# Interleaving the output projection, layer norm and transposes of one 512-token stage with the key, value and query products of the next

## The chip, the cores and the metric

The kernel runs on all eight cores of one Trainium2 chip, each core with its own 2048 prompt tokens and 16 of the 128 sample sequences. No core waits for another. The metric is device time in microseconds (us) of the slowest core; three runs of the kernel before gave a median of 1798.86 us (1798.74 to 1804.01).

## The reference, cut to what matters

One decoder layer: two token mixers side by side (windowed attention and a gated linear recurrence), merged by gates, an output projection, a layer norm, then a gated feed-forward network with a short convolution, and a second layer norm.

```python
qa, ka, va, hq, hf, hi, hg, ga, gb = split_columns(x @ w_in_l)
o_attn, attn_state = attn_fn(...qa, ka, va...)
o_hg, hg_state = hgrn_fn(q, k, v, log_f)          # from hq, hf, hi
o_hg = rms_norm(o_hg, norm_g_l) * silu(hg)
merged = sigmoid(ga) * o_attn + sigmoid(gb) * o_hg
x = layer_norm(DEEPNORM_ALPHA * x + merged @ w_out_l, ln1_g_l, ln1_b_l)
ffn_out, conv_state = conv_ffn(x, ...)            # up products, conv, gelu, down products
x = layer_norm(DEEPNORM_ALPHA * x + ffn_out, ln2_g_l, ln2_b_l)
```

The model width is 1024, the feed-forward width 2816. The change touches what lies between `merged` and the first up product of `conv_ffn`.

## The kernel before

A core works through five stages. Stage 0 holds a halo of the prompt and the sample tokens; stages 1 to 4 hold 512 prompt tokens each, as four rows j = 0 to 3 of 128 tokens. `step_order` writes out by hand one list, `ORDER`, of steps (stage, name, indices). Every engine walks this one list and takes from it the steps that are its own, strictly in this order, so moving a step in the list moves its matmuls on TensorE, its evacuation on ScalarE (ACT), its arithmetic on VectorE (DVE), its weight loads and token loads on SyncE's queue (SP) and its few operations on GpSimd (POOL) all at once.

A stage goes: `mixers` (dense products of gates, woven with attention and recurrence), `merge` (output projection and first layer norm, woven with the keys, values and queries of the next stage), `up` (44 up products with conv and gelu) and `down` (down products, woven with the forget-gate products of the next stage).

The steps that matter here, with the engines that take part:

- `gb, half, j`: a gate product. TensorE 8 matmuls of 128x512, ACT a tanh from PSUM into `sb_tg` (L960), DVE one operation into the gate tile `sp_gt` (L1184).
- `mrg j`: DVE only. Three operations on 128x1024 (L1284, L1286, L1290) that merge both mixers of row j into `sb_mb`; there are two such buffers, and row j waits for the transposes of row j-2 (`tr_m`).
- `mtr j`: TensorE transposes the merged row (8 transposes, L814) into PSUM, ACT copies the result to `mT` in `sp_kb` (L1037).
- `wo j half`: TensorE multiplies row j of `mT` by one half of the output weights (8 matmuls). It waits first for the copy of `mtr j`. DVE adds the residual from `xtok` (a part of `sb_xe`) into `sp_x` (L1296). `xtok` has one buffer per row, which holds one half at a time: at `wo j 0` SP queues the load of the second half (`load_tokens`), which waits until DVE has used the first (`res1`).
- `ln1 j`: DVE statistics, mean and two scaling operations (L1112 to L1122); in between ACT computes the reciprocal root (L1043, L1045).
- `xb j`: ACT rounds the row to bf16 in the single buffer `sb_xb` (L1052). `xtr j`: TensorE transposes it (L827), ACT copies it to `x1T` in `sp_ke` (L1057). After the transposes of the last row TensorE waits at once for that copy.
- `kd i`, `kv j`, `q i` of the next stage: 8 matmuls each on TensorE and one evacuation on ACT (L918, L940, L945). They depend on nothing of the present stage's merge. Ahead of the first `kd`, ACT copies the halo of keys and values (L1097, L1098).
- `unit u`: the weights of a unit (1 MB in bf16) are needed from here. There are three weight buffers; at unit number i SP queues the load of unit i+2, which waits for the last product with unit i-1 (L1499, L1508). The load for the values unit (`U_KV`) so stands at the step `unit U_KD` and waits for `wo 3 0`; everything that SP has after it waits too.

PSUM banks go round in rings: `wo`, `kd`, `kv`, `q` and the gates share three banks, and a fill waits until the bank of three fills before is released: by ACT's evacuation for `kd`, `kv`, `q` and the gates, by DVE's residual (`res1`) for `wo`. Transposes and mixers use three other banks.

For stages 1 to 3 the list before has, for the first half, `mrg 0, mtr 0, mrg 1, wo 0 0, kd 0, mtr 1, mrg 2, wo 1 0, kd 1, mtr 2, ...`, and for the second `wo 0 1, ln1 0, kv 0, wo 1 1, ln1 1, kv 1, xb 0, xtr 0, wo 2 1, ln1 2, kv 2, xb 1, xtr 1, wo 3 1, ...`, then the eight `q` and the last `xtr`. Stage 4 has no next stage, so its transposes and output products stand alone.

Of the kernel before, what the change touches and what calls it, by code (L numbers as in the profile page):

```python
# [25 lines left out]
U_F, U_KD, U_KV, U_Q, U_HI, U_HG, U_GB, U_GA, U_O, U_UP, U_DN = 0, 4, 5, 6, 8, 10, 12, 14, 16, 18, 29  # L26
# [35 lines left out]
def step_order():  # L62
# [6 lines left out]
    def put(st, *steps):  # L69
        o.extend((st, s) for s in steps)  # L70

    def rows(st):
        return [0, 1, 2, 3] if st else [3, 4]
# [13 lines left out]
    def keys(st):  # L87
        return [("unit", U_KD)], [("kd", i) for i in range(4)], [("unit", U_KV)] + [("kvm",)] * (st == 0), [("kv", j) for j in (range(4) if st else (2, 3, 4))]

    def queries(half):  # L90
        return [("unit", U_Q + half)], [("q", 4 * half + i) for i in range(4)]
# [24 lines left out]
    def mixers(st):  # L116
        dense = []
        for half in range(2):
            dense += [[("unit", U_HI + half)] * (n == 0) + [("hi", half, j)] for n, j in enumerate(range(4 if st else 5))]
        for kind, u, half in (("ga", U_GA, 0), ("ga", U_GA, 1), ("hg", U_HG, 0), ("gb", U_GB, 0), ("hg", U_HG, 1), ("gb", U_GB, 1)):  # L120
            dense += [[("unit", u + half)] * (n == 0) + [(kind, half, j)] for n, j in enumerate(rows(st))]
        items = [(j, k) for j in (range(4) if st else (3,)) for k in range(4)]
        back = []
        for n, (j, k) in enumerate(items):
            back.append([("meta", j)] * (k == 0) + [("sc", j, k)] + ([("av",) + items[n - 1]] if n else []))
        if st:
            heads = [s for m in range(4) for s in ([("hga", m)], [("hgo", m), ("hgu", m)])]
            rest = back[8:] + [[("av",) + items[-1]]]
            back = back[:8] + [s for pair in zip(heads, rest) for s in pair] + rest[len(heads):]
            for n in range(4):  # L130
                back[n].append(("ket", 4 + n))
        else:
            back += [[("av",) + items[-1], ("hgu", 0)]] + [[("satt", n)] for n in range(4)]
            back = [[("ket", h)] for h in range(4, 8)] + [[] for _ in range(4)] + back + [[("hgu", 1)], [("hgu", 2)], [("str",), ("hga", 3)]]
            back += [[] for _ in range(len(dense) - len(back))] + [[("hgo", 3), ("hgu", 3), ("hga", 4)]]
            back += [[("sb", b)] for b in range(16)] + [[("hgo", 4)]]
        if st == 2:
            put(0, ("ln2", 4))
        for n in range(max(len(dense), len(back))):
            if st > 1 and n % 4 == 0 and n < 16:  # L140
                put(st - 1, ("ln2", n // 4))
            if n < len(dense):
                put(st, *dense[n])
            if n < len(back):
                put(st, *back[n])

    def merge(st, nxt):

        r = rows(st)
        ku, kd, vu, kv = keys(nxt) if nxt else ([], [], [], [])  # L150
        put(st, ("unit", U_O), ("mrg", r[0]), ("mtr", r[0]))
        for n, j in enumerate(r):
            if n + 1 < len(r):
                put(st, ("mrg", r[n + 1]))
            put(st, ("wo", j, 0))
            if nxt:
                put(nxt, *(ku if n == 0 else []), kd[n])
            if n + 1 < len(r):
                put(st, ("mtr", r[n + 1]))
        put(st, ("unit", U_O + 1))  # L160
        for n, j in enumerate(r):
            put(st, ("wo", j, 1), ("ln1", j))
            if nxt:
                put(nxt, *(vu if n == 0 else []), kv[n])
            if n:
                put(st, ("xb", r[n - 1]), ("xtr", r[n - 1]))
        for half in range(2):
            if nxt:
                u, q = queries(half)
                put(nxt, *u, *q)  # L170
            if half == 0:
                put(st, ("xb", r[-1]))
        put(st, ("xtr", r[-1]))

    def first_merge():

# [52 lines left out]

    begin(0)  # L230
    mixers(0)
    first_merge()
    begin(1)
    for st in range(1, NST):
        nxt = st + 1 if st + 1 < NST else 0
        mixers(st)
        merge(st, nxt)
        up(st)
        down(st, nxt)
    put(NST - 1, *[("ln2", j) for j in range(4)])  # L240
    return o


ORDER = step_order()
UNITS = [(st, s[1]) for st, s in ORDER if s[0] == "unit"]
SLOT = {su: i % NWB for i, su in enumerate(UNITS)}
# [1482 lines left out]
```

## Time and profile before

| | us |
|---|---|
| median of three runs | 1798.86 |
| the profiled execution | 1798.94 |
| its span, slowest core (core 1) | 1797.9 |
| spans of the eight cores | 1782.5 to 1797.9 |
| TensorE busy on core 1 | 1434.3 (80%) |
| VectorE busy | 963.7 (54%) |
| ScalarE busy | 747.8 (42%) |
| GpSimd busy | 197.8 (11%) |
| mean granted TensorE clock | 0.891 |

Engines are PE (TensorE matmul), PEld (its weight load), DVE, ACT, POOL and SP; times are from the start of the span. The granted clock is a share of 2.4 GHz. In a timeline a row merges instructions of one kind; the bracket is the time that the engine stood idle before it and what it waited for. Where no bracket stands, the row follows the one before on its engine.

### The profile page before, as it was taken

To read this page: it belongs to the slowest core of one execution; us is meant where nothing else is said; L and a number is where in the kernel's file an instruction comes from. 1 tells how busy PE (TensorE), PEld (TensorE's weight loads), DVE (VectorE), ACT (ScalarE), POOL (GpSimd) and SP (SyncE) were. 2 spreads that over 40 slices of the span, in tenths; PEclk is the share of its full clock that TensorE was granted. 3 is DMA by queue.
4 is the path that set the end of the run, shared out by engine and by line. 5 is a ranking of instruction groups with operands and counts; after the bars stand their busy time and mean duration, and the time that the engine had idled before them with its cause. 6 is when DMAs were issued, how large, how long until landed. Compare 5 with 4: busy or idle time off the path is not lost.

```text
span 1797.9 us, 27414 instructions; the slowest of 8 cores (1782.5 to 1797.9 us)
## 1 busy us (share of the span) xinstructions
PE 1434.3 (80%) x8636; PEld 711.6 (40%) x8636; DVE 963.7 (54%) x1941; ACT 747.8 (42%) x1334; POOL 197.8 (11%) x255
## 2 busy tenths in 40 slices
PE   4556983467897799997886999889779998875994
PEld 3233653223443355443443444344334443432442
DVE  1342146554355468655565475656547666564744
ACT  2343122244463366433643554355245444633530
POOL 1120100011111000121110001212000021210001
PEclk9788575698899999998989999999999998996997
DMA  9899639989952433784232343373324442331342
GB/s 175 187 224 213 135 89 263 186 211 164 164 118 100 152 126 124 180 210 123 95 120 107 129 162 141 104 207 106 140 100 164 145 149 82 111 125 59 141 152 83
DMA packets 65437, 259.21 MB, mean 144 GB/s; under 512 B 8226, under 2 KB 29858, under 8 KB 41586
## 3 DMA queue, kind: packets, MB, share of 16 engines
q1 hardware_dynamic: 52482, 211.36, 34.2%
q0 software_dynamic: 12816, 46.11, 17.9%
q8 instruction: 74, 1.21, 0.3%
q14 instruction: 65, 0.53, 0.1%
HBM read 258.57 MB, written 60.45 MB: 177 GB/s over the span
## 4 chain that ended last, share of the span: by engine, by line
PE 64%; DMA 10%; DVE 10%; ACT 7%; issue 7%; POOL 1%; DVEq 0%; ACTq 0%; SPq 0%; POOLq 0%
PE pb L535 28%; PE pb L542 19%; PE pb L852 5%; DMA sb_wbuf<-W 2%; PE pb L579 2%; DMA ss_xmT<-xmT 2%; PE pb L581 2%; DVE sb_stat L1112 2%; DVE sp_gt L1164 1%; PE pb L552 1%; DMA ss_kTc<-s 1%; DMA metakv<-sb_kv 1%; DMA Wb<-sb_wbuf 1%; DMA sb_xe<-xstok 1%; PE pb L680 1%
## 5 line engine op out<-in xcount | busy, mean ns | idle before, releaser
L535 PE MATMUL pb<-sp_ke,sb_wbuf 128*128 128x512 bf16 x1408 | 313.6, 381 | 4.5 <-ACT sp_ke L1057 4.5
L535 PEld LDWEIGHTS pb<-sp_ke,sb_wbuf 128*128 128x128 bf16 x1408 | 136.2, 98 | 161.7 <-issue 7.8
L542 PE MATMUL pb<-sb_wbuf,sb_xTb 128*128 128x512 bf16 x576 | 149.7, 411 | 8.2 <-ACT sb_v_st L940 4.6
L542 PE MATMUL pb<-sb_wbuf,sp_xTb 128*128 128x512 bf16 x576 | 147.8, 407 | 5.2 <-DMA sb_wbuf<-Wb 5.2
L960 ACT ACTIVATE sb_tg<-pb 128x512 f32<-128x512 f32 x108 | 64.1, 593 | 173.1 <-PE pb L542 172.6
L535 PE MATMUL pb<-sb_xTb,sb_wbuf 128*128 128x512 bf16 x448 | 106.4, 399 | 16.7 <-DMA sb_xTb<-xT 10.6
L1202 DVE TENSOR_TENSOR sb_xe<-sb_xe,sb_masks 128x512 bf16<-128x512 bf16 x136 | 59.4, 454 | 102.3 <-ACT sb_xe L989 99.7
L1074 ACT ACTIVATE sp_rg<-pb 128x512 f32<-128x512 f32 x88 | 52.6, 598 | 128.2 <-PE pb L535 128.2
L535 PE MATMUL pb<-sp_xTb,sb_wbuf 128*128 128x512 bf16 x448 | 101.9, 387 | 0.0
L852 PE MATMUL pb<-sb_wbuf,sb_xe 128*128 128x512 bf16 x448 | 98.3, 379 | 0.0
L542 PE MATMUL pb<-sb_wbuf,sp_kb 128*128 128x512 bf16 x256 | 75.3, 448 | 22.8 <-ACT sp_kb L1037 22.8
L542 PEld LDWEIGHTS pb<-sb_wbuf,sb_xTb 128*128 128x128 bf16 x576 | 56.0, 104 | 76.7 <-issue 26.6
L535 PE MATMUL pb<-ss_xTw,sb_wbuf 128*128 128x256 bf16 (+1 forms) x288 | 44.9, 322 | 50.1 <-DMA sb_wbuf<-W 34.1
L1329 DVE SCALAR_TENSOR_TENSOR sp_rg<-sp_rg,sb_cw 128x512 f32<-128x512 f32 (+1 forms) x110 | 73.9, 672 | 19.7 <-ACT sp_rg L1077 17.7
L542 PEld LDWEIGHTS pb<-sb_wbuf,sp_xTb 128*128 128x128 bf16 x576 | 55.5, 103 | 71.3 <-issue 19.7
L1331 DVE SCALAR_TENSOR_TENSOR sp_rg<-sp_rg,sb_cw 128x512 f32<-128x512 f32 (+1 forms) x110 | 73.8, 671 | 11.5
L989 ACT ACTIVATE sb_xe<-pb 128x512 bf16<-128x512 f32 x136 | 73.3, 593 | 10.7 <-PE pb L552 10.7
L1446 POOL CAST sp_bufA<-sp_gt 128x512 bf16<-128x512 f32 x32 | 26.8, 837 | 460.9 <-DVE sp_gt L1154 460.9
L535 PEld LDWEIGHTS pb<-sb_xTb,sb_wbuf 128*128 128x128 bf16 x448 | 45.4, 102 | 75.5 <-issue 29.0
L542 PE MATMUL pb<-sb_wbuf,ss_xTw 128*128 128x512 bf16 x200 | 55.6, 433 | 19.1 <-DMA sb_wbuf<-W 18.5
L1077 ACT ACTIVATE sp_rg<-pb,sb_cb,sb_cw 128x512 f32<-128x512 f32 x88 | 68.0, 773 | 0.0
L579 PE MATMUL pb<-sb_v_st,sb_xe 128*128 128x65 bf16 x272 | 55.9, 206 | 14.7 <-DVE sb_xe L1202 14.5
(261 smaller groups left out, 2443.8 us busy)
## 6 DMA issues: line engine op xcount, KB each, us to landing
sb_wbuf<-Wb SPq DMA_DIRECT2D x134, 1024.0 KB, 5.6
sb_wbuf<-W POOLq DMA_DIRECT2D x24, 1024.0 KB, 13.9
Wb<-sb_wbuf SPq DMA_DIRECT2D x24, 1024.0 KB, 11.6
Wb<-W POOLq DMA_DIRECT2D x11, 1024.0 KB, 13.0
sb_xe<-xtok SPq DMA_DIRECT2D x34, 256.0 KB, 5.7
y<-sp_x SPq DMA_DIRECT2D x16, 512.0 KB, 3.0
ss_s0f<-s SPq DMA_DIRECT2D x8, 512.0 KB, 5.2
ss_kTc<-s SPq DMA_DIRECT2D x8, 512.0 KB, 5.2
```

The source lines that it names most:

```text
L535: ins = pe.matmul(pb[b][:, 0:n], lhsT=w[:, k, c4 * 128:(c4 + 1) * 128], rhs=rhs(k), start=(k == 0), stop=(k == 7))
L542: ins = pe.matmul(pb[b][0:m, :], lhsT=lhs(k), rhs=w[:, k, :], start=(k == 0), stop=(k == 7))
L579: pe.matmul(o, lhsT=e[:, h2, c2 * 128:c2 * 128 + 128], rhs=v_st[:, j + 1, k, :], start=True, stop=False)
L581: ins = pe.matmul(o, lhsT=em[ks, h2, c2 * 128:c2 * 128 + 128], rhs=vm[ks, c2, :], start=False, stop=True)
L852: ins = pe.matmul(pb[b][:, :], lhsT=t["hT"][m][:, jr:jr + 128], rhs=w[U_DN + 3 * chh + kg][:, kq, :], start=(m == 0), stop=(m == NFF - 1))
L960: act.activation(out=tg[n % 2][:], in_=pb[bank(kind, st, half, j)][:, :], func=AF.Tanh, scale=0.5).then_inc(*G["tg"].up(st, kind, half, j))
L989: act.activation(out=eT[n % 3][:, h2, :], in_=pb[bank("sc", st, j, k, h2)][:, :], func=AF.Exp).then_inc(*G["eT"].up(st, j, k, h2))
L1074: act.activation(out=t["uc"][m % 2][:, 2:514], in_=pb[b][:, :], func=AF.Copy).then_inc(*G["uc"].up(st, m))
L1077: act.activation(out=t["ct"][m % 2][:], in_=pb[b][:, :], func=AF.Identity, scale=cw[:, m, 2:3], bias=cb[:, m:m + 1]).then_inc(*G["ct"].up( ...
L1202: ins = dve.tensor_tensor(out=e, in0=e, in1=masks[:, mi:mi + 2, :].unsqueeze(2).broadcast_to([128, 2, 2, 128]), op=ALU.mult)
L1329: dve.scalar_tensor_tensor(out=co, in0=u1, scalar=cw[:, m, 1:2], in1=co, op0=ALU.mult, op1=ALU.add).then_inc(*G["conv1"].up(st, m))
L1331: dve.scalar_tensor_tensor(out=co, in0=u0, scalar=cw[:, m, 0:1], in1=co, op0=ALU.mult, op1=ALU.add).then_inc(*G["conv"].up(st, m))
```

## The change

It alters only `step_order`. The steps `mrg 0` and `mrg 1` of stages 1 to 4 move from `merge` into `mixers`, behind the second and the fourth of the last four gate products (`gb 1 1`, `gb 1 3`). In stages 1 to 3 each `kd` moves ahead of the `wo j 0` of its round, so that it stands between `mtr j` and `wo j 0`, and with the first of them `unit U_KD`. `xb 0` to `xb 2` move ahead of the next `ln1`, and the transposes `xtr` of stages 1 to 3 move back: `xtr 0` behind `wo 2 1`, `xtr 1` behind the first query product, `xtr 2` behind the fourth, `xtr 3` ahead of the last. In stage 4 the order on TensorE stays the same. Stage 0 is untouched.

```diff
--- before.py
+++ after.py
@@ -143,34 +143,45 @@
                 put(st, *dense[n])
             if n < len(back):
                 put(st, *back[n])
+            if st and n in (29, 31):
+                put(st, ("mrg", (n - 29) // 2))
 
     def merge(st, nxt):
 
-        r = rows(st)
-        ku, kd, vu, kv = keys(nxt) if nxt else ([], [], [], [])
-        put(st, ("unit", U_O), ("mrg", r[0]), ("mtr", r[0]))
-        for n, j in enumerate(r):
-            if n + 1 < len(r):
-                put(st, ("mrg", r[n + 1]))
-            put(st, ("wo", j, 0))
-            if nxt:
-                put(nxt, *(ku if n == 0 else []), kd[n])
-            if n + 1 < len(r):
-                put(st, ("mtr", r[n + 1]))
-        put(st, ("unit", U_O + 1))
-        for n, j in enumerate(r):
-            put(st, ("wo", j, 1), ("ln1", j))
-            if nxt:
-                put(nxt, *(vu if n == 0 else []), kv[n])
-            if n:
-                put(st, ("xb", r[n - 1]), ("xtr", r[n - 1]))
-        for half in range(2):
-            if nxt:
-                u, q = queries(half)
-                put(nxt, *u, *q)
-            if half == 0:
-                put(st, ("xb", r[-1]))
-        put(st, ("xtr", r[-1]))
+        if not nxt:
+            put(st, ("unit", U_O), ("mtr", 0))
+            for j in range(4):
+                if j < 2:
+                    put(st, ("mrg", j + 2))
+                put(st, ("wo", j, 0), *([("mtr", j + 1)] if j < 3 else []))
+            put(st, ("unit", U_O + 1))
+            for j in range(4):
+                put(st, ("wo", j, 1), *([("xb", j - 1)] if j else []), ("ln1", j), *([("xtr", j - 1)] if j else []))
+            put(st, ("xb", 3), ("xtr", 3))
+            return
+        ku, kd, vu, kv = keys(nxt)
+        put(st, ("unit", U_O), ("mtr", 0))
+        put(nxt, *ku)
+        for j in range(4):
+            put(nxt, kd[j])
+            if j < 2:
+                put(st, ("mrg", j + 2))
+            put(st, ("wo", j, 0), *([("mtr", j + 1)] if j < 3 else []))
+        put(st, ("unit", U_O + 1), ("wo", 0, 1), ("ln1", 0))
+        put(nxt, *vu, kv[0])
+        put(st, ("wo", 1, 1), ("xb", 0), ("ln1", 1))
+        put(nxt, kv[1])
+        put(st, ("wo", 2, 1), ("xtr", 0), ("xb", 1), ("ln1", 2))
+        put(nxt, kv[2])
+        put(st, ("wo", 3, 1), ("xb", 2), ("ln1", 3))
+        (u0, q0), (u1, q1) = queries(0), queries(1)
+        put(nxt, kv[3], *u0, q0[0])
+        put(st, ("xtr", 1))
+        put(nxt, *q0[1:])
+        put(st, ("xtr", 2), ("xb", 3))
+        put(nxt, *u1, *q1[0:3])
+        put(st, ("xtr", 3))
+        put(nxt, q1[3])
 
     def first_merge():
```

## Rows read from the trace of the kernel before

**Rows 1.** Page, chain that ended last: share of the span by engine.
```profile
PE 64%; DMA 10%; DVE 10%; ACT 7%; issue 7%; POOL 1%; DVEq 0%; ACTq 0%; SPq 0%; POOLq 0%
```
**Rows 2.** Stretch table, up phase of stage 2: length, busy by engine, granted clock, DMA.
```profile
1003.80:1080.00 76.20, 76.19 (x354) 34.54 (x355) 52.84 (x109) 40.44 (x67) 0.00 (x0) 1.00 0.41 149
```
**Rows 3.** Timeline of PE, stage 1: start, us, what, idle before it.
```profile
545.94 12.26 PE L542 MATMUL pb<-sb_wbuf,sb_xTb 128*128 128x512 bf16 x56
563.69 1.01 PE L814 MATMUL pb<-sb_ident,sb_mb 128*128 128x128 bf16 x8 [5.49 <-DVE sb_mb L1290]
566.07 3.57 PE L542 MATMUL pb<-sb_wbuf,sp_kb 128*128 128x512 bf16 x8 [1.37 <-ACT sp_kb L1037]
...
571.49 0.61 PE L814 MATMUL pb<-sb_ident,sb_mb 128*128 128x128 bf16 x8
573.57 1.89 PE L542 MATMUL pb<-sb_wbuf,sp_kb 128*128 128x512 bf16 x8 [1.47 <-ACT sp_kb L1037]
...
584.62 1.89 PE L542 MATMUL pb<-sb_wbuf,sp_kb 128*128 128x512 bf16 x8 [1.47 <-ACT sp_kb L1037]
...
593.45 3.08 PE L542 MATMUL pb<-sb_wbuf,sp_xTb 128*128 128x512 bf16 x8 [3.49 <-DMA sb_wbuf<-Wb]
...
603.35 0.61 PE L827 MATMUL pb<-sb_ident,sb_xb 128*128 128x128 bf16 x8 [2.87 <-ACT sb_xb L1052]
...
635.38 0.61 PE L535 MATMUL pb<-sp_gt,sb_wbuf 128*128 128x130 bf16 x8 [1.62 <-ACT sp_ke L1057]
```
**Rows 4.** Timeline of DVE, stage 1: gates, merge, layer norm.
```profile
555.67 0.69 DVE L1184 SCALAR_TENSOR_TENSOR sp_gt<-sb_tg,sp_gt 128x512 bf16<-128x512 f32 x1 [0.87 <-ACT sb_tg L960]
...
559.73 1.22 DVE L1284 TENSOR_TENSOR sp_rg<-sp_rg,sp_gt 128x1024 f32<-128x1024 bf16 x1
...
563.65 1.23 DVE L1284 TENSOR_TENSOR sp_rg<-sp_rg,sp_gt 128x1024 f32<-128x1024 bf16 x1
...
590.07 0.69 DVE L1296 SCALAR_TENSOR_TENSOR sp_x<-sb_xe,pb 128x512 f32<-128x512 f32 x1 [2.76 <-PE pb L542]
...
594.53 1.28 DVE L1122 SCALAR_TENSOR_TENSOR sp_x<-sp_x,sb_rs,sb_lnp 128x1024 f32<-128x1024 f32 x1 [0.68 <-ACT sb_rs L1045]
598.87 0.69 DVE L1296 SCALAR_TENSOR_TENSOR sp_x<-sb_xe,pb 128x512 f32<-128x512 f32 x1 [3.05 <-PE pb L542]
...
602.82 1.28 DVE L1122 SCALAR_TENSOR_TENSOR sp_x<-sp_x,sb_rs,sb_lnp 128x1024 f32<-128x1024 f32 x1 [0.17 <-DVE sp_x L1116]
```
**Rows 5.** Timeline of PE, stages 2 and 4.
```profile
917.34 12.26 PE L542 MATMUL pb<-sb_wbuf,sp_xTb 128*128 128x512 bf16 x56
...
963.51 1.89 PE L542 MATMUL pb<-sb_wbuf,sb_xTb 128*128 128x512 bf16 x8 [1.64 <-DMA sb_wbuf<-Wb]
...
1003.81 6.42 PE L535 MATMUL pb<-sp_ke,sb_wbuf 128*128 128x512 bf16 x29 [1.52 <-ACT sp_ke L1057]
...
1586.76 12.26 PE L542 MATMUL pb<-sb_wbuf,sp_xTb 128*128 128x512 bf16 x56
...
1658.15 42.15 PE L535 MATMUL pb<-sp_ke,sb_wbuf 128*128 128x512 bf16 x185 [1.48 <-ACT sp_ke L1057]
```
**Rows 6.** Timeline of SP's queue, stage 1: DMA issues.
```profile
570.51 0.33 SPq L1520 DMA_DIRECT2D sb_xe<-xtok  x1
586.59 0.33 SPq L1508 DMA_DIRECT2D sb_wbuf<-Wb  x1
587.03 1.62 SPq L1520 DMA_DIRECT2D sb_xe<-xtok  x3
```
**Rows 7.** DMA issues, 957 to 972 us (KB each, median us to landing); landing of sb_xe.
```profile
sb_xe<-xtok SPq DMA_DIRECT2D x3, 256.0 KB, 6.0
...
DMA to landing us min/median/max: 2.3/5.7/18.9
```
**Rows 8.** Timeline of ACT, stage 1: rounding of row 0.
```profile
602.16 1.05 ACT L1052 ACTIVATE sb_xb<-sp_x 128x1024 bf16<-128x1024 f32 x1
```
**Rows 9.** Timeline of DVE, stage 4: the residual that opens the norm of row 0.
```profile
1625.81 0.69 DVE L1296 SCALAR_TENSOR_TENSOR sp_x<-sb_xe,pb 128x512 f32<-128x512 f32 x1 [1.03 <-PE pb L542]
```

## Prediction, made before the changed kernel ran

> **What bounds the kernel now.** I read the chain of waits first: 64% of the span is TensorE, and DMA, DVE and ACT share the rest [rows 1]. Then the table of stretches tells where TensorE lacks work. An up phase is full: 76.19 of 76.20 us busy, at granted clock 1.00, the 2.4 GHz level [rows 2]. Nothing can be won there by a new order. The stretch between the last gate product and the first up product is another matter, and the timeline of PE says why. In stage 1 the gates end at 545.94 + 12.26 = 558.2 and the first up product starts at 635.4: 77.2 us [rows 3]. The work in it is 24 groups of 8 matmuls (8 `wo`, 4 `kd`, 4 `kv`, 8 `q`) at 1.73 us from start to start (12.26 us for the seven groups of the last gates) and 8 groups of transposes at 0.45, together 45 us [rows 3]. So 32 us are idle or at the lower clock. Stage 2 takes 929.6 to 1003.8, 74.2 us [rows 5]; stage 3 repeats it within 0.1; stage 4, with only its own 8 products, takes 1599.0 to 1658.15, 59.1 us [rows 5]. The idle pieces have five names: 5.49 us for the first merge on DVE; 1.4 to 1.5 us ahead of each `wo j 0` for ACT's copy of the transposes; the load of the values unit; about 2.9 us ahead of each of three `xtr` for `xb`; and 1.6 us for the last copy [rows 3]. The first one also costs clock: after it the first product took 3.57 instead of 1.89 us [rows 3].
>
> **Part one: merges among the gates, key products as cover.** I lay out the new order with durations of stage 1 and call the end of the gate products 0. A merge takes DVE 3.92 us (559.73 to 563.65), a gate operation 0.6, a residual 0.65 [rows 4]. DVE has done the gate of `gb 1 1` at 556.3, that is -1.9 [rows 4]. It then runs `mrg 0` to 2.0, the two remaining gates to 3.2 (each is delayed by up to 3 us; behind it stands only `mrg 1`, and the bank of a gate product is released by ACT, so TensorE does not feel it), `mrg 1` to 7.1, `mrg 2` to 11.0, a residual to 11.7, `mrg 3` to 15.6, a residual to 16.2. TensorE: `mtr 0` at 2.15 instead of 5.49, `kd 0` to 4.3 (from transposes to a product that needs them are 2.08 us [rows 3], now filled by `kd`), `wo 0 0` to 6.1, `mtr 1` when `mrg 1` is there at 7.25, `kd 1`, `wo 1 0` to 11.15, `mtr 2`, `kd 2` (its bank is the one of `wo 0 0`, released at 11.7), `wo 2 0` to 15.2, `mtr 3` at 15.75, `kd 3` once the residual of row 1 frees its bank at 16.2, `wo 3 0` to 19.8. Before, `wo 3 0` ended at 584.62 + 1.73 - 558.2 = 28.15 [rows 3]. Gain 8.3 us in stage 1; now DVE is what ends last there, not TensorE. In stages 2 and 3 the same subtraction gives 8.9 and 8.1. `kd 3` now lies inside this half as well.
>
> The keys unit is needed at 2.6 instead of 11.2. Its load waits for the last `hg` product, four groups before the end (-6.9), and the value load's 5.3 to 6.9 us (below) puts its landing between -1.6 and 0: no new wait, by 2.6 us.
>
> **Part two: a wait that the change moves.** With `unit U_KD` ahead of `wo 0 0`, the load of the values unit comes ahead of the token load of row 0 in SP's queue, and that load waits for `wo 3 0`. Before, this token load was issued at 570.51, 16 us ahead of the values load at 586.59, and only the three of rows 1 to 3 stood behind it [rows 6]. Now all four stand behind. The residual of `wo 0 1`, and with it the whole layer norm of row 0, waits for those tokens. Call the end of `wo 3 0` T. The values weights land at T + 5.3 (stage 2: `kd 3`, `wo 0 1` and 1.64 us idle) or T + 6.9 (stage 1: 586.6 to 593.45) [rows 3, 5, 6]. Between T and `kv 0` two groups lay before and only one lies now, so this idle grows by 1.73 us. No trace shows the token load of row 0 so placed. The nearest rows are the three that did follow the values load, with a median landing of 6.0 us [rows 7]; bounds are the 2.3 and 18.9 us of all loads into this tile [rows 7]. I take 6.0 plus 0.45 for the issue: the residual of row 0 starts at T + 6.5 (stage 1: T + 8), against 590.07 - 586.35 = 3.7 before [rows 3, 4].
>
> **Part three: layer norm and the moved transposes.** Before, rows went round in a circle: `wo j` of the next row waited behind `xtr` on TensorE, `xtr` for `xb`, `xb` for DVE, and DVE for `wo`. DVE stood idle about 3 us a row [rows 4]. After, `wo 2 1` no longer waits for `xtr 0`, so DVE runs its rows back to back: 5.74 us for the first (590.07 to 595.81, with a wait for ACT) and 5.23 for each other (598.87 to 604.10) [rows 4]. The residual of row 3 ends at T + 6.5 + 5.74 + 2 x 5.23 + 0.7 = T + 23.4. It frees the bank of the second query product. The third one's bank is freed by the values' evacuation, which stands in ACT's queue behind the root of row 3 and goes through at about T + 26.3 (statistics, root and evacuation behind the residual). From there TensorE has no more waits: two `q` and a transpose (3.9), three `q` (5.2), the last transpose with its copy (2.2, as 633.14 to 635.38 before), one `q` (1.7): T + 39.3. The last transposes can run: row 3 is normed at T + 6.5 + 5.74 + 15.7 = T + 27.9, rounded 1.05 us later [rows 8]. `q 7` does not cover the last copy, since the wait stands directly behind the transposes.
>
> First up product at 19.8 + 39.3 = 59.1 in stages 2 and 3 instead of 74.2, and 60.6 in stage 1 instead of 77.2: gains of 15.1, 15.1 and 16.6.
>
> **Stage 4.** The merge half has no `kd`, but DVE was late there too. By the same DVE times `wo 3 0` starts at about 17.9 and the residual of `wo 0 1` at 21.5, against 1625.81 - 1599.0 = 26.8 [rows 9]: 5.3. With rests at the lower clock as before I take 4.7. From this residual to the up product were 32.3 us [rows 5, 9]; with `xb` ahead of the next `ln1`, `xtr 0` comes a row earlier and DVE runs packed: 5.74 + 15.7 + rounding 1.2 + transposes and copy at the lower clock 2.6 = 25.3, plus 0.3 twice for a `wo` that comes late. Gain 6.4, together 11.
>
> **Sum and what pays it back.** 16.6 + 15.1 + 15.1 + 11 = 58 us off a profiled execution of 1798.94, which lies 0.1 above the median: **1741 us**. Behind the stretch comes the up phase, where TensorE is full; its first units are loaded when `kv 3` and `q 3` are done, 19 and 16 us ahead of need in the new order, so nothing there takes the gain back. A reordering adds no instruction.
>
> At the dense end the Trainium skill (TensorE: Matmul & The Clock Gate, Part 1) speaks against the change. What the row shows: 76 us of unbroken matmuls, with all eight cores at the same work, were granted 1.00 [rows 2]. The page says that three or more cores of a die in dense matmuls draw the die to 13/16 of the clock. By this trace it does not hold here.
>
> **Rivals.** (A) The token load lands late, because it follows 1 MB of weights on every core: residual of row 0 at T + 12 to T + 15 instead of 6.5. Each us of it moves three stages: 1758 to 1767. For it: the 18.9 us maximum; against it: the median of 6.0 right behind the same weights [rows 7]. (B) TensorE runs more of the stretch at the lower clock level, after its new pauses (TensorE waits up to 5 us for the values weights). A group there costs 1.7 us more (3.57 against 1.89 [rows 3]); six of the 24 groups so make 10 us a stage, of which about half lies in waits for DVE: 1756. Against it stands the 1.00 of [rows 2], and that a group right after a wait of 1.4 us ran at full clock [rows 3]. By the page's 13/16 the 45 us of a stretch would cost some 10 us as well, an estimate from that page. (C) Only the merge half gains (8.4 x 3 + 4.7 = 30), because ACT, which now takes `xb` ahead of the root of the next row and of the values' evacuation, keeps banks of the ring and TensorE goes in the old circle: 1769. (D) The tokens land early (2.3 us) and both halves gain more: 4 us in each of three stages less: 1729. (E) The other side, by one mechanism: the token load in SP's queue. Stage 2 breaks even when 19.8 + 32.8 + x is 74.2, x = 21.6 us after T; to be slower by 6 us in all, x has to reach 27 in each of three stages, to pay for stage 4 as well: 1805. The longest landing seen is 18.9 [rows 7]. (F) That the order doesn't act: the same list drives every engine, so it must; only if DVE were the end of all of it already, which its 3 us rests deny [rows 4]: 1798.
>
> **How the numbers follow.** Forecast 0.66 (1741, by itself 1732 to 1752), A 0.10, B 0.06, C 0.08, D 0.05, E 0.03, F 0.02. The range takes in D and the near part of A and B: 1728 to 1760 leaves out C, E, F and the far part of A and B, about 0.2. This kernel's measurement tells 0.3% (5.4 us) from no change. Faster by more: 0.95, within: 0.02, slower: 0.03.
>
> **What would show it.** In the profile after: idle before the first `mtr` 2 us instead of 5.5; no rests of 1.4 us ahead of `wo j 0` in stages 1 to 3; DVE without rests between the four merges; a longer wait of `kv 0` for weights (3.4 us in stages 2 and 3, 5 in stage 1); a new wait of DVE's residual L1296 for `xtok` in the trace; the three `xtr` waits gone; stretches of 59 to 61 us in stages 1 to 3 and 48 in stage 4. I would be wrong if that token wait is over 10 us, or if the granted clock of the up phase falls.

## The result and the profile after

The changed kernel is faster: the ratio of its executions to those of the kernel before is 0.9697, 95% interval 0.9662 to 0.9732; beside the later experiments it was timed again and gave 0.9654 (0.9630 to 0.9678). On a median of 1801.43 us before, 0.9697 is 54.6 us (48 to 61). The profiled execution took 1740.14 us, against 1798.94 before. The median of four, 1751.08 us, takes in an execution of 1911.83 us in which one die was granted a lower clock, as happens to the kernel before too, and the ratios leave such executions out. Forecast were 1741 us and 1728 to 1760.

| | before | after |
|---|---|---|
| profiled execution, us | 1798.94 | 1740.14 |
| its span, slowest core | 1797.9 (core 1) | 1739.1 (core 3) |
| mean of the eight spans | 1791.3 | 1731.7 |
| stretch of stage 1 / 2 / 3 / 4 | 75.1 / 74.0 / 75.7 / 59.9 | 58.2 / 58.7 / 58.3 / 48.1 |

A stretch is the time from the end of the last gate product (the row of 12.26 us for its seven groups) to the start of the first up product on PE; each is a median over the eight cores. The four fell by 61.4 us together and the mean span by 59.6. In these two kernels they vary by under 3.5 us from core to core, while the end of stage 1's gates lies anywhere from 543 to 562 us. So I judge the experiments by their stretches.

The section on the change leaves one thing out, which its diff shows: `mrg 2` and `mrg 3` come one round earlier as well, in stages 1 to 4. `mrg 2` stood behind `wo 0 0` in the list and now stands ahead of it, so DVE no longer has the residual of `wo 0 0` to wait for before it merges row 2; the same holds for `mrg 3` and `wo 1 0`. The experiments on the merges need this.

The page of the kernel after, its head and its chain of work (answers to [rows 1]), then the table of stretches of stage 2 on core 3 (columns as in [rows 2]): the merge half, the second half, the up phase.

```profile
span 1739.1 us, 27414 instructions; the slowest of 8 cores (1717.9 to 1739.1 us)
...
PE 62%; DMA 13%; DVE 11%; issue 7%; ACT 5%; POOL 1%; DVEq 0%; ACTq 0%; SPq 0%; POOLq 0%
```
```profile
913.60:932.90 19.30, 16.27 (x97) 7.91 (x97) 15.53 (x16) 7.84 (x11) 0.00 (x0) 1.00 0.22 85
932.90:972.10 39.20, 32.09 (x161) 14.44 (x159) 19.43 (x25) 16.79 (x29) 0.00 (x0) 0.96 0.43 161
972.10:1048.00 75.90, 75.87 (x352) 34.48 (x353) 52.55 (x109) 40.14 (x66) 0.00 (x0) 1.00 0.42 153
```

The halves last 19.3 and 39.2 us; the up phase is as full, and as fast, as in [rows 2]. The share of DMA in the chain rose from 10% to 13%. The timeline of PE in stage 2, after, says where (answers to [rows 3, 5]):

```profile
915.69 0.61 PE L825 MATMUL pb<-sb_ident,sb_mb 128*128 128x128 bf16 x8 [2.04 <-DVE sb_mb L1301]
916.13 1.89 PE L546 MATMUL pb<-sb_xTb,sb_wbuf 128*128 128x512 bf16 x8
917.86 1.89 PE L553 MATMUL pb<-sb_wbuf,sp_kb 128*128 128x512 bf16 x8
920.62 0.61 PE L825 MATMUL pb<-sb_ident,sb_mb 128*128 128x128 bf16 x8 [0.87 <-DVE sb_mb L1301]
...
938.22 3.13 PE L553 MATMUL pb<-sb_wbuf,sb_xTb 128*128 128x512 bf16 x8 [3.40 <-DMA sb_wbuf<-Wb]
...
953.16 1.89 PE L546 MATMUL pb<-sb_xTb,sb_wbuf 128*128 128x512 bf16 x8 [0.56 <-ACT sb_v_st L951]
...
958.31 3.61 PE L546 MATMUL pb<-sb_xTb,sb_wbuf 128*128 128x512 bf16 x16 [0.82 <-ACT sb_v_st L951]
...
969.40 1.89 PE L546 MATMUL pb<-sb_xTb,sb_wbuf 128*128 128x512 bf16 x8 [1.41 <-ACT sp_ke L1068]
972.13 3.18 PE L546 MATMUL pb<-sp_ke,sb_wbuf 128*128 128x512 bf16 x14 [0.84 <-ACT sp_bufA L956]
```

The first transposes wait 2.04 us instead of 5.5 to 5.9, the product behind them runs at full clock (1.89, not 3.57), no `wo j 0` waits, and the three waits of `xtr` for `xb` are gone. TensorE's wait of `kv 0` for its weights grew: 3.40 us instead of 1.64, and it now costs clock (3.13 us for that product; it took longer than the 1.89 of full clock on 21 of 24 occasions, counting stages 1 to 3 of the eight cores). The waits of 0.56, 0.82 and 0.84 us for evacuations are new and small. DVE in the same stage, after (answers to [rows 4]), shows the new wait for tokens and the packed norms behind it:

```profile
938.81 0.69 DVE L1307 SCALAR_TENSOR_TENSOR sp_x<-sb_xe,pb 128x512 f32<-128x512 f32 x1 [4.93 <-DMA sb_xe<-xtok]
...
944.48 0.68 DVE L1307 SCALAR_TENSOR_TENSOR sp_x<-sb_xe,pb 128x512 f32<-128x512 f32 x1
...
949.62 0.68 DVE L1307 SCALAR_TENSOR_TENSOR sp_x<-sb_xe,pb 128x512 f32<-128x512 f32 x1
```

`wo 3 0` ends at 932.93, so the residual of row 0 starts 5.9 us behind it, and the other rows follow every 5.1 to 5.7 us, without the rests of 3 us.

### The profile page after: what moved, and what is told of

Same layout as the page of the kernel before. It is cut to its first block, busy times and chain, and to the rows that moved or that the text cites. A ratio compares the mean times of both kernels' runs of the same rounds, so it can differ in the third digit from the quotient of the medians.

```text
span 1739.1 us, 27414 instructions; the slowest of 8 cores (1717.9 to 1739.1 us)
## 1 busy us (share of the span) xinstructions
PE 1426.8 (82%) x8636; PEld 708.2 (41%) x8636; DVE 965.1 (55%) x1941; ACT 747.7 (43%) x1334; POOL 199.2 (11%) x255
## 4 chain that ended last, share of the span: by engine, by line
PE 62%; DMA 13%; DVE 11%; issue 7%; ACT 5%; POOL 1%; DVEq 0%; ACTq 0%; SPq 0%; POOLq 0%
PE pb L546 28%; PE pb L553 17%; DMA sb_wbuf<-W 5%; PE pb L863 5%; DMA Wb<-sb_wbuf 3%; DMA sb_wbuf<-Wb 2%; PE pb L590 2%; PE pb L592 2%; DVE sb_stat L1123 2%; DVE sp_gt L1175 1%; PE pb L563 1%; PE pb L691 1%; PE pb L689 1%; DMA ss_kTc<-s 1%; DVE sp_rg L1150 1%
## 5 line engine op out<-in xcount | busy, mean ns | idle before, releaser
L553 PEld LDWEIGHTS pb<-sb_wbuf,sp_xTb 128*128 128x128 bf16 x576 | 55.9, 103 | 74.8 <-issue 24.6
L546 PE MATMUL pb<-ss_xTw,sb_wbuf 128*128 128x256 bf16 (+1 forms) x288 | 43.8, 317 | 51.4 <-DMA sb_wbuf<-W 36.2
L1342 DVE SCALAR_TENSOR_TENSOR sp_rg<-sp_rg,sb_cw 128x512 f32<-128x512 f32 (+1 forms) x110 | 73.8, 671 | 11.5
L553 PE MATMUL pb<-sb_wbuf,sp_kb 128*128 128x512 bf16 x256 | 64.2, 400 | 5.5 <-ACT sp_kb L1048 5.5
L546 PEld LDWEIGHTS pb<-sp_xTb,sb_wbuf 128*128 128x128 bf16 x448 | 43.4, 99 | 59.5 <-issue 12.5
```

The source lines that it names most:

```text
L546: ins = pe.matmul(pb[b][:, 0:n], lhsT=w[:, k, c4 * 128:(c4 + 1) * 128], rhs=rhs(k), start=(k == 0), stop=(k == 7))
L553: ins = pe.matmul(pb[b][0:m, :], lhsT=lhs(k), rhs=w[:, k, :], start=(k == 0), stop=(k == 7))
L1342: dve.scalar_tensor_tensor(out=co, in0=u0, scalar=cw[:, m, 0:1], in1=co, op0=ALU.mult, op1=ALU.add).then_inc(*G["conv"].up(st, m))
```

## The experiments

Sums and differences of stretches in us. Each value is a median over the eight cores of one profiled execution:

| kernel | stages 1, 2, 3, 4 | sum | against |
|---|---|---|---|
| before | 75.1, 74.0, 75.7, 59.9 | 284.6 | |
| merges alone | 70.4, 70.3, 71.6, 56.9 | 269.2 | before -15.4 |
| keys alone | 75.1, 73.8, 74.8, 59.9 | 283.6 | before -1.0 |
| norms alone | 64.5, 65.3, 64.3, 53.0 | 247.2 | before -37.4 |
| after | 58.2, 58.7, 58.3, 48.1 | 223.2 | before -61.4 |
| after, merges undone | 64.3, 64.9, 63.2, 53.2 | 245.6 | after +22.4 |
| after, keys undone | 60.5, 61.2, 60.5, 47.4 | 229.5 | after +6.3 |
| after, late wait | 56.7, 57.2, 56.6, 47.1 | 217.6 | after -5.6 |
| after, tokens first | 57.2, 57.7, 57.2, 47.4 | 219.5 | after -3.7 |
| and fourth key last | 57.0, 56.0, 55.5, 47.3 | 215.8 | tokens first -3.7 |
| residuals ahead | 51.2, 51.5, 50.5, 47.4 | 200.6 | after -22.6 |
| the same, values first | 51.4, 52.2, 51.5, 47.2 | 202.3 | residuals ahead +1.7 |
| residuals ahead, merges earlier | 49.8, 50.5, 49.3, 46.2 | 195.9 | residuals ahead -4.7 |

Differences of about 1 us in one stage are scatter: the changed kernel again, below, gave 47.0 in stage 4 where it had 48.1, and single stages of some experiments differ by 5 us between cores (58.9 to 64.0 in stage 1 with the keys undone). Undoing the keys, the late wait and the order of the loads don't touch stage 4, and yet its 47.1 to 47.4 puts 0.7 to 1.0 us into their sums against the changed kernel. By stages 1 to 3 alone they are +7.0 (keys undone), -4.7 (late wait) and -3.1 (tokens first).

### Merges alone

```diff
             if n < len(back):
                 put(st, *back[n])
+            if st and n in (29, 31):
+                put(st, ("mrg", (n - 29) // 2))
...
-        put(st, ("unit", U_O), ("mrg", r[0]), ("mtr", r[0]))
+        put(st, ("unit", U_O), ("mtr", r[0]))
         for n, j in enumerate(r):
-            if n + 1 < len(r):
+            if 0 < n < len(r) - 1:
                 put(st, ("mrg", r[n + 1]))
```

> The kernel before, with only the merges of rows 0 and 1 moved among the last gate products. Theory (the halves are set by DVE's merges, then by the circle of layer norms): the first transposes start about 2.1 us behind the last gate product instead of 5.5, and at full clock, so the product behind them takes 1.9 us and not 3.6; the other rests of 1.4 us ahead of each wo stay. The stretch from the last gate product to the first up product falls by 5 to 6 us in stages 1 to 3 (from about 74 to 77 to 69 to 71) and by about 5 in stage 4 (60 to 55), 21 us in all. Rival (the gates that now wait behind a merge on DVE hold TensorE up, or DVE is late anyway): under 2 us a stage.

Measured: 4.7, 3.7, 4.1 and 3.0 us, 15.4 in all. The merges act as expected, but the clock does not, and the gain is smaller. Timeline of PE of this kernel, stage 2, core 0:

```profile
931.42 0.61 PE L816 MATMUL pb<-sb_ident,sb_mb 128*128 128x128 bf16 x8 [2.03 <-DVE sb_mb L1292]
933.39 3.06 PE L544 MATMUL pb<-sb_wbuf,sp_kb 128*128 128x512 bf16 x8 [1.37 <-ACT sp_kb L1039]
936.25 2.44 PE L537 MATMUL pb<-sb_xTb,sb_wbuf 128*128 128x512 bf16 x8
```

The transposes come as early as in the full change, but behind them stands a second rest, for the copy, and the product runs at the lower clock all the same (3.06 and 2.44 instead of 1.89 twice: 1.7 us lost). I had counted that clock as won. It was lost on 18 of 24 occasions in stages 1 to 3. The merge half, from the gates to the end of `wo 3 0`, then lasts 24.0 us, and 22.3 where the clock stayed up.

This kernel is not quite the merges of the change: `mrg 2` and `mrg 3` stay behind the residuals of rows 0 and 1. In stage 4 that costs a wait at the last transposes, which the order of the change does not have (first line: merges alone, core 0; second: the changed kernel with its keys undone, core 1, both stage 4):

```profile
1611.55 0.61 PE L816 MATMUL pb<-sb_ident,sb_mb 128*128 128x128 bf16 x8 [0.97 <-DVE sb_mb L1292]
1570.85 0.61 PE L825 MATMUL pb<-sb_ident,sb_mb 128*128 128x128 bf16 x8
```

The merge half of stage 4 lasts 22.3 us with the first and 19.8 with the second (medians; with either, some cores lose clock there).

### Keys alone

```diff
-            put(st, ("wo", j, 0))
             if nxt:
                 put(nxt, *(ku if n == 0 else []), kd[n])
+            put(st, ("wo", j, 0))
```

> The kernel before, with only the key products (and with them the keys unit) ahead of each first-half output product. Theory: key products cover the copies of the transposes, the merge half falls by about 6 us with the fourth key product in it; but the values load now stands ahead of row 0's token load in SP's queue, so the residual of row 0 starts 6.5 to 8 us behind wo 3 0 instead of 3.7, which costs about 3 us in stages 2 and 3 and little in stage 1: stretches shorter by 3 to 6 us in stages 1 to 3, 12 us in all, stage 4 unchanged. Rival (the token load comes late without cost, since values weights are waited for anyway): 6 us in each of the three stages.

Measured: 1.0 us in all, which the scatter of the stages doesn't tell from nothing. Both sides were mispriced. Timeline of DVE, stage 2, core 4:

```profile
939.63 0.69 DVE L1296 SCALAR_TENSOR_TENSOR sp_x<-sb_xe,pb 128x512 f32<-128x512 f32 x1 [3.10 <-PE pb L542]
...
958.52 0.69 DVE L1296 SCALAR_TENSOR_TENSOR sp_x<-sb_xe,pb 128x512 f32<-128x512 f32 x1 [5.14 <-DMA sb_xe<-xtok]
```

In this order the merge of row 2 stands on DVE behind the residual of `wo 0 0`, and a key product ahead of `wo 0 0` makes that residual later: DVE rests 3.10 us. `wo 3 0` ends at 952.42, 25.5 us behind the gates (926.9), where I had 22. Behind it the second half lasts 48.2 us (to 1000.6) instead of 45.6: the tokens and the missing key product under the values load take back 2.6. Key products shorten the merge half here by about 3 us (28.2 to 25.5 in stage 2, medians), and the second half takes it back.

### Norms alone

```diff
-            put(st, ("wo", j, 1), ("ln1", j))
...
-                put(st, ("xb", r[n - 1]), ("xtr", r[n - 1]))
...
+        put(st, ("unit", U_O + 1), ("wo", 0, 1), ("ln1", 0))
...
```
(The second half word for word as in the changed kernel, the merge half as before.)

> The kernel before, with only the second half in the new order (xb ahead of the next ln1, xtr moved back). Merges, key products and the token load stay as before, so row 0's residual starts 3.7 us behind wo 3 0. Theory: DVE norms the four rows back to back and the half from wo 3 0 to the first up product falls from 45.6 to 49 us to about 36.5: 9 us less in stages 2 and 3, 12 in stage 1, 6 in stage 4, 36 to 38 us in all, more than the same part brings in the full change, where the token load costs it 3 us a stage. Rival (banks of the ring, held by evacuations behind the roots on ACT, keep TensorE in the old circle): under 4 us a stage.

Measured: 10.6, 8.7, 11.4 and 6.9 us, 37.4 in all: as expected, and 61% of what the full change gained. The circle `wo`, norm, `xb`, `xtr` was the largest part of the idle time.

### Merges undone, keys undone

In the changed kernel, the `mrg` steps behind the gates again (and `mrg j+1` ahead of round j, as before); and, in another kernel, each `kd` behind its `wo j 0` again, with `unit U_KD`:

```diff
-            if st and n in (29, 31):
-                put(st, ("mrg", (n - 29) // 2))
...
         for j in range(4):
+            if j < 3:
+                put(st, ("mrg", j + 1))
             put(nxt, kd[j])
-            if j < 2:
-                put(st, ("mrg", j + 2))
```

> The changed kernel with the merges of rows 0 and 1 back behind the gate products; key products and second half stay new. Theory: first transposes at 5.5 us, lower clock behind them, and the merge of row 2 again behind the residual of wo 0 0 on DVE, so that wo 3 0 ends 6 us later; second half unchanged. Stretches of 64 to 65 us in stages 1 to 3 and 52 in stage 4, some 22 us in all, more than the 15.4 us that the merges alone gave. Rival (the parts add): 62 us.

```diff
-        put(nxt, *ku)
         for j in range(4):
-            put(nxt, kd[j])
             if j < 2:
                 put(st, ("mrg", j + 2))
-            put(st, ("wo", j, 0), *([("mtr", j + 1)] if j < 3 else []))
+            put(st, ("wo", j, 0))
+            put(nxt, *(ku if j == 0 else []), kd[j])
+            put(st, *([("mtr", j + 1)] if j < 3 else []))
```

> The changed kernel with the key products back behind each output product (and with them the token load of row 0 back ahead of the values load). Theory: the merge half as in the kernel with merges alone, wo 3 0 ends 24 us behind the gates instead of 19.3, but the second half takes 36.6 us as in the kernel with the norms alone instead of 39.3: 60.6 us in stages 1 to 3, so that the key products are worth 2 us a stage net. Rival (keys are worth their 1.4 us rests, four a stage): 64 us.

Measured: +22.4 for the merges, where some 22 were expected, and +7.0 for the keys in stages 1 to 3, where 6 were. The parts don't add: 15.4 + 1.0 + 37.4 = 53.8 us alone, 61.4 together. Of the missing 7.6, 1.9 lie in stage 4, which has no key products: the merge halves of 22.3 and 19.8 us above put them down to the earlier `mrg 2` and `mrg 3`, which the kernel with the merges alone lacks. Of the rest, 4.7 lie in the merge halves of stages 1 to 3. In stage 2 (medians) the merge half takes 28.2 us before, 24.0 with the merges alone, 25.5 with the keys alone and 19.3 with both, 2.0 less than the sum of the two gains would leave. The second half adds up: 45.8 before, 48.3 with the keys, 37.0 with the norms, 39.4 with both.

Which of the moved merges the key products need, no run tells. With the keys undone `mrg 2` and `mrg 3` stand early, with the merges alone they don't, and both take 24.0 us. So without keys their place is worth nothing in stages 1 to 3; no kernel had the keys and the first two merges moved without them. Timeline of PE with the keys undone, stage 2, core 1:

```profile
915.00 0.61 PE L825 MATMUL pb<-sb_ident,sb_mb 128*128 128x128 bf16 x8 [2.04 <-DVE sb_mb L1301]
916.98 1.89 PE L553 MATMUL pb<-sb_wbuf,sp_kb 128*128 128x512 bf16 x8 [1.37 <-ACT sp_kb L1048]
...
941.16 2.55 PE L553 MATMUL pb<-sb_wbuf,sb_xTb 128*128 128x512 bf16 x8 [2.04 <-DMA sb_wbuf<-Wb]
...
974.24 10.95 PE L546 MATMUL pb<-sp_ke,sb_wbuf 128*128 128x512 bf16 x50 [0.84 <-ACT sp_bufA L956]
```

The rests of 1.4 us are back, but the values weights are waited for only 2.04 us: a part of what keys give in the first half comes out of the second. The first product behind the two rests is at full clock on this core; on six others it was not in this stage.

### Late wait

TensorE's wait for the last copy of `x1T` stands at the first up product instead of behind the transposes.

```diff
-                    if j == rows(st)[-1]:
+                    if j == rows(st)[-1] and not 0 < st < NST - 1:
                         pe.wait_ge(*G["x1T"].at(st, j))
...
+                    if kind == "u" and m == 0 and 0 < st < NST - 1:
+                        pe.wait_ge(*G["x1T"].at(st, 3))
```

> The changed kernel, with TensorE's wait for the last copy of x1T moved from behind the last transposes to the first up product of stages 1 to 3, so that the last query product covers the copy. Theory: the rest of 1.4 us ahead of that query product goes, stretches fall by 1.4 us to about 57.0 in stages 1 to 3; rival (the copy is late whatever stands in between, behind evacuations on ACT): under 0.5 us.

Measured: 1.5, 1.5 and 1.7 us in stages 1 to 3, and the wait of 1.41 us is gone on all cores. The change had put a query product behind `xtr 3` as if to cover the copy, and the wait stood in between; this is what that cost.

### Tokens first, and the fourth key last

SP's queue gets the values load just ahead of the token load of row 3; then, in addition, `kd 3` goes behind `wo 3 0`.

```diff
                 elif kind == "wo" and s[2] == 0:
+                    if s[1] == 3 and 0 < st < NST - 1:
+                        load(INDEX[st + 1, U_KD] + NWB - 1)
                     load_tokens(st, s[1], 1)
```
(and no such load at `unit U_KD` of stages 2 to 4)

> The changed kernel, with the load of the values unit queued on SP behind the token loads of rows 0 to 2 (just ahead of that of row 3); no other order changes. Theory A (the late tokens set the second half through DVE): the residual of row 0 starts about 2 us behind wo 3 0 instead of 6.5, kv 0 waits for its weights as before, TensorE becomes the bound and the stretch falls from 58.5 to about 54.5 us in stages 1 to 3, 12 us in all. Theory B (the values weights, for which TensorE waits 3 to 4 us, set it): the tokens come early and the stretches stay at 58 to 59 us.

Measured: 1.0, 1.0 and 1.1 us in stages 1 to 3: nearer to theory B, though not nothing. Timeline of DVE, stage 2, core 3, with `wo 3 0` ending at 931.14:

```profile
933.14 0.69 DVE L1307 SCALAR_TENSOR_TENSOR sp_x<-sb_xe,pb 128x512 f32<-128x512 f32 x1 [1.04 <-PE pb L553]
...
941.96 0.69 DVE L1307 SCALAR_TENSOR_TENSOR sp_x<-sb_xe,pb 128x512 f32<-128x512 f32 x1 [3.08 <-PE pb L553]
```

The tokens did come: the residual of row 0 starts at T + 2.0 instead of T + 5.9. But that of row 1 starts at T + 10.8 instead of T + 11.6. It waits for `wo 1 1`, which stands on TensorE behind `kv 0`, which waits for its weights. Two chains, tokens and weights, ended within 0.8 us of each other. Timeline of PE there:

```profile
936.55 3.23 PE L553 MATMUL pb<-sb_wbuf,sb_xTb 128*128 128x512 bf16 x8 [3.52 <-DMA sb_wbuf<-Wb]
939.57 2.27 PE L553 MATMUL pb<-sb_wbuf,sp_kb 128*128 128x512 bf16 x8
```

```diff
-            put(nxt, kd[j])
+            put(nxt, *kd[j:j + 1] if j < 3 else [])
...
+        put(nxt, kd[3])
```

> The kernel with the tokens first, and in addition the fourth key product behind wo 3 0, as in the kernel before. Theory (with early tokens the second half is set by when kv 0 lets wo 1 1 through, and so by the values load that wo 3 0 releases): the key product fills 1.7 of the 3.5 us of that wait, no lower clock follows, wo 1 1 ends about 1.3 us earlier behind wo 3 0 and wo 3 0 itself 0.3 us earlier: stretches of 55.5 us in stages 1 to 3 instead of 57.2. Rival (what counts is DVE's merges and norms alone): 57 us, unchanged.

Measured: 1.7 us in stages 2 and 3 (0.2 in the median of stage 1, where cores lie between 55.3 and 60.1). Timeline of PE, stage 2, core 1:

```profile
941.77 1.89 PE L554 MATMUL pb<-sb_wbuf,sb_xTb 128*128 128x512 bf16 x8 [1.81 <-DMA sb_wbuf<-Wb]
```

The wait is 1.81 us and the clock stays up. So with early tokens it was the weights chain that set the second half. What a shorter weights chain brings while the tokens are late was not run.

### Residuals ahead: a faster order

Tokens first, fourth key last, late wait, and a second half in which `wo 1 1` needs no `kv 0`, and no residual stands on DVE behind a norm that it doesn't need:

```diff
+        put(st, ("unit", U_O + 1), ("wo", 0, 1), ("wo", 1, 1), ("ln1", 0))
+        put(nxt, *vu, kv[0], kv[1])
+        put(st, ("wo", 2, 1), ("xb", 0), ("ln1", 1))
+        put(nxt, kv[2])
+        put(st, ("wo", 3, 1), ("xtr", 0), ("xb", 1), ("ln1", 2))
+        (u0, q0), (u1, q1) = queries(0), queries(1)
+        put(nxt, kv[3], *u0, q0[0], q0[1])
+        put(st, ("xtr", 1), ("xb", 2), ("ln1", 3))
+        put(nxt, *q0[2:])
+        put(st, ("xtr", 2), ("xb", 3))
+        put(nxt, *u1, *q1[0:2])
+        put(st, ("xtr", 3))
+        put(nxt, *q1[2:4])
```

> Tokens first, fourth key product behind wo 3 0, late wait for x1T, and a new order of the second half: wo 1 1 and its residual ahead of kv 0 and of the first norm, and each further wo one step ahead of the norms. Theory: what is left of the second half are TensorE's circle with DVE (a wo waits for the bank of a residual that DVE has queued behind a norm) and the wait for the values weights; both go, TensorE is nearly full from wo 3 0 on (17 groups of 1.73, four transposes: 31.5 to 33 us) and the stretch falls to 50 to 52 us in stages 1 to 3; stage 4 as in the changed kernel, 48. Against the changed kernel 20 to 25 us less, some 1715. Rival (ACT, behind the roots, holds the banks): 54 us or more.

Measured: 51.2, 51.5 and 50.5 us, 7.0 to 7.8 less a stage, and a ratio to the kernel before of 0.9524 (0.9494 to 0.9554); the median was 1724.09 us. Timeline of PE, stage 2, core 3: from `wo 3 0` on, one rest is left.

```profile
932.88 3.62 PE L552 MATMUL pb<-sb_wbuf,sp_kb 128*128 128x512 bf16 x16
936.57 3.61 PE L552 MATMUL pb<-sb_wbuf,sb_xTb 128*128 128x512 bf16 x16
940.02 1.89 PE L552 MATMUL pb<-sb_wbuf,sp_kb 128*128 128x512 bf16 x8
...
959.07 3.62 PE L545 MATMUL pb<-sb_xTb,sb_wbuf 128*128 128x512 bf16 x16
963.53 1.67 PE L545 MATMUL pb<-sp_ke,sb_wbuf 128*128 128x512 bf16 x7 [0.84 <-ACT sp_bufA L957]
```

Four things differ from the changed kernel here. The late wait brought 1.5 to 1.7 us a stage by itself, early tokens and a late fourth key 1.2 to 2.8 together; the rest, 3.0 to 4.3 us if these add, is the new order of the second half, which no run has alone. Stage 1 keeps a wait for the values weights on some cores (2.21 us on core 3).

The changed kernel itself, beside it on the same chip:

> The changed kernel again, beside the others on the same chip. Theory: stretches of 58 to 59 us in stages 1 to 3 and 48 in stage 4 as in its first profile, and a ratio to the kernel before of 0.967, since the stretches differ from core to core by under 2 us while the time at which a core reaches its first stretch differs by 19 us, in both kernels.

Measured: ratio 0.9654 (0.9630 to 0.9678), and on the four cores of die 1 (for die 0 see the last section) 58.6, 58.6, 58.4 and 47.0 us. The two intervals don't touch, so the new order is faster than the change.

The kernel with the residuals ahead, and the values load ahead of all token loads again:

> The kernel with the residuals ahead, but with the values load again ahead of all token loads in SP's queue, as in the changed kernel. It prices the late tokens where TensorE does not wait for weights. Theory: residual of row 0 at 6 us behind wo 3 0 instead of 3.5, of which 2 us reach the first up product: 52.5 to 53 us in stages 1 to 3 instead of 51. Rival (hidden, since TensorE has kv 0 and kv 1 to do): 51 us.

Measured: 51.4, 52.2 and 51.5: 0.2 to 1.0 us a stage, between the rival and the expectation, and not clear of the scatter. Its timeline of DVE (stage 2, core 0) shows both residuals waiting for the late tokens. TensorE had `kv 0` and `kv 1` to do meanwhile, and then, for the evacuation of a values product, waited 0.42 us on this core and 0.55 to 1.07 us on the others, a wait that the kernel with the residuals ahead doesn't have:

```profile
930.65 1.33 DVE L1308 SCALAR_TENSOR_TENSOR sp_x<-sb_xe,pb 128x512 f32<-128x512 f32 x2 [5.87 <-DMA sb_xe<-xtok]
```

### Merges earlier

```diff
-            if st and n in (29, 31):
-                put(st, ("mrg", (n - 29) // 2))
+            if st and n in (28, 30):
+                put(st, ("mrg", (n - 28) // 2))
```

> The kernel with the residuals ahead, and the merges of rows 0 and 1 one gate product earlier still (behind the first and the third of the last four). Theory: DVE, which ends last in the merge half, fills its rests of 1 us between gates earlier; first transposes 1 us instead of 2 behind the last gate product, stretches about 1 us shorter in all four stages (50, 50.5, 49.5 and 46.5 us), 4 us in all. Rival (gates that wait behind a merge hold ACT's tanh and with it a bank): no gain, or a rest within the gate products.

Measured: 1.4, 1.0, 1.2 and 1.2 us, 4.7 in all. The first transposes wait 0.80 us, and the merge half of stages 1 to 3 takes 18.1 us on the cores where it took 18.9: this 0.8 is clear, the rest of the gain is within the scatter. Timeline of PE, stage 2, core 4:

```profile
906.85 0.61 PE L824 MATMUL pb<-sb_ident,sb_mb 128*128 128x128 bf16 x8 [0.80 <-DVE sb_mb L1302]
```

The median was 1717.07 us, the ratio to the kernel before 0.9523 (0.9503 to 0.9543). The ratio doesn't tell it from the kernel with the residuals ahead; the stretches, shorter in all four stages, do.

## Why the prediction was right, and where it was not

**The sum.** Forecast 58 us, measured 58.8 in the profiled execution, 61.4 in the stretches and 54.6 (48 to 61) by the ratio. That 1741 met 1740.14 within a microsecond is luck: the slowest core was another one each time, and the stages missed by more. By stage: 60.6, 59.1, 59.1 and 48 us were forecast, 58.2, 58.7, 58.3 and 48.1 are the medians. The largest miss is stage 1, by 2.4 us, where I carried 1.5 us more for the values load from [rows 3] into the tokens; there the residual of row 0 started 6.1 us behind `wo 3 0` (median; 6.8 on core 3), not 8, and `kv 0` waited some 3.5 us for its weights (3.94 on core 3), not 5. "Stage 3 repeats it within 0.1" was true of core 1 only: the median over the cores is 75.7 before, not 74.2, so that stage gained 17.4 instead of 15.1.

**Merge half.** Right by its steps in stages 1 to 3: 2.15 us to the first transposes (2.04), DVE the last to end, `wo 3 0` at 19.8 (19.3, on every core). That the keys need the moved merges, `mrg 2` ahead of the residual of row 0 among them, was in the working of the whole, but I had not seen it as a condition. The expectation for the keys alone missed by 11 us, most of it for this reason: their merge halves fell by 2.7 to 3.9 us where I had 6.

**The moved token load.** Its place was right, and in stages 2 and 3 its size: T + 5.9 against T + 6.5 in stage 2, and the values wait 3.40 against 3.4. **The step that failed is its price**: "Each us of it moves three stages". The run with the tokens first took 3.9 us of it away and gained 1.0. What I had left out is that `wo 1 1` stands behind `kv 0` on TensorE, so that the weights chain ends 0.8 us ahead of the token chain: row 1 at T + 10.8. The forecast held because the chain I followed was the later one, if by little. Rival D, tokens early at 1729, was mispriced for the same reason: it was 3 us, not 12. Whether tokens later than these (A, E) would cost one for one, as the prediction has it, was not tried: no run delayed them further.

**Second half.** 39.3 was forecast, 39.2 came in stage 2 of core 3. The large waits in it were those of the working: the third query product behind the values' evacuation (0.82) and 1.41 for the last copy. "From there TensorE has no more waits" missed one: in stage 2, on all eight cores, the first up product waited 0.84 us for the evacuation of a query product (stages 1 and 3 have none there over 0.4 us). It was balanced, since the third query product came 0.9 us earlier than I had it, at T + 25.4.

**Stage 4.** 11 us forecast, 4.7 of it from the merges and 6.4 from the norms; 11.8 measured, by medians of the halves 4.7 and 7.2 (3.0 and 6.9 for each alone). The merges alone fall short in part because `mrg 2` and `mrg 3` stay late there.

**Rivals.** B (the lower level after new waits) was seen, in one place of the stretch: `kv 0` took 3.13 us behind its wait of 3.40. The clock granted over the whole second half was 0.96, and DVE, waiting for tokens then, was late anyway; no run prices it by itself. Of the 13/16 that the Trainium skill states (TensorE: Matmul & The Clock Gate, Part 1) the two compared profiles show nothing: up phases of stages 1 to 3 were granted 1.00 on all eight cores. C (ACT's order holds the banks) is refuted by the run with the norms alone: 37.4 us. F falls with every row above, and A and E with the 5.9 us.

## What to carry to other kernels

When work is moved on one list for all engines, write down for each engine what stands behind what, and follow two chains, not one: here the tokens and the weights ended within 0.8 us of each other. Early tokens alone bought 1.0 us a stage, a shorter wait for the weights on top of them 1.7 in two of the three stages, and these with a late wait and a new order of the norms 7 to 8. Put work that waits for nothing between a step and the one that needs its copy, but look where the wait itself stands: cover behind it covers nothing. Where a queue waits in order, try a load that waits long behind those that wait short; here that was worth 0.2 to 1.1 us a stage.

## What the runs showed of the hardware that I had not expected

In the second profile of the changed kernel the four cores of die 0 were granted 0.81 of the clock through their up phases, while those of die 1 were granted 1.00. Core 0, two dense stretches:

```profile
1050.00:1110.00 60.00, 60.00 (x230) 24.85 (x229) 35.28 (x72) 26.57 (x44) 0.00 (x0) 0.81 0.35 123
1400.00:1460.00 60.00, 58.63 (x231) 24.51 (x229) 31.12 (x64) 26.49 (x43) 0.00 (x0) 0.81 0.34 123
```

So "by this trace it does not hold here" was true of one execution, not of the kernel. The Trainium skill (TensorE: Matmul & The Clock Gate, Part 1) says that a die is drawn to 13/16 of the clock once three of its cores run dense matmuls, and that this holds while the load lasts. Die 0 of this profile agrees with the size. Die 1 beside it, and all eight cores in the thirteen other profiles, were granted 1.00 in the up phases of stages 1 to 3 at the same kind of load, and there the measurement decides. It is no effect of the change, since the kernel before has it too.

Two short rests with transposes between them cost clock or not, in the same order of work. Behind rests of 2.03 and 1.37 us the first output product of stages 1 to 3 took longer than 2.5 us on 18 of 24 occasions in the kernel with the merges alone (3.06 on core 0, stage 2), and on 17 of 24 with the keys undone; on the others it ran at full clock, in 1.89 us, as on core 1 in stage 2 with the keys undone. I found nothing that tells the two cases apart. With a key product in place of the second rest, as in the changed kernel, it took 1.89 on 23 of 24 and 1.95 on one.
